# Two dense tiles summed in PSUM over all rounds, first U products ahead of the gate store, last LayerNorm in six groups

## Chip, core and metric

The kernel runs on one core of a Trainium2 chip. The metric is device time in microseconds, the median of three runs. Its engines are named PE (matrix products), DVE (vector), ACT (scalar functions, here mostly copies that round fp32 to fp32r), POOL (issues indirect gathers) and SP (issues all other DMAs). All keep their own program order and meet at semaphores.

## What is computed

```python
def encoder_layer(x, ...):                 # 256 prompt + 1024 sample tokens, D = 1024
    ...                                    # projections, differential attention, Fourier mixing
    x = layer_norm(ALPHA * x + mix, ln1_g, ln1_b)
    x = layer_norm(ALPHA * x + peer(x, wq, subkeys, u, v), ln2_g, ln2_b)

def peer(x, wq, subkeys, u, v):            # per token: 8 heads x 16 of 16384 experts
    q = x @ wq; sc = q . subkeys           # two halves of 128 keys
    best, eidx = top16(top16(sc[0]) + top16(sc[1]))
    g = softmax(best)
    act = gelu(x . u[eidx]); coef = g * act
    return sum_k coef * v[eidx]
```

## The kernel before

The ten tiles of 128 tokens go through the PEER layer in two ways. **Gathered tiles** (5: two of the prompt, three of the sample, `NG_P`, `NG_S`): POOL gathers the 128 chosen rows of U, then of V, of each tile, one indirect DMA of 512 KB per slot, and DVE multiplies each row in (L1786 for U, L1797 for V). **Dense tiles** (5, `ND`, the last five of the sample): the gates are spread over all 16384 experts, stored to memory, and PE computes the layer for all experts, 128 chunks of 128 experts. Four chunks make a **round**; there are 32 rounds, 0 to 31, and they take the program's second half. Chunk `c` uses U buffer `c % 3`.

In a round PE first computes the U products of its four chunks (`activations`, L1335, 48 matmuls of 320 columns each, into twin0 for even and twin1 for odd chunks), then the V sums of the five dense tiles (`sums`, L1346, 24 matmuls of 512 columns per tile). fp32 is split into a rounded high and a low part, hence three products each. ACT makes the high parts and the gelu, DVE the low parts (`u_lo` L1577, `v_lo` L1583, `lo_part` L1825) and the multiplication by the gates (`gated_part`). The sums of tile 0 to 4 go to the PSUM tensors

```python
acc = [twin[2], twin[3], twin[0], twin[1], twin[2]]
```

and after each round DVE adds each of the five to the tile in SBUF (`add`, L1832).

DVE is the engine whose order is written out by hand. A string gives it for each round: `p` is the addition of tile 4 of the round before, `1` is one item, `g0` to `g3` and `l0` to `l3` are the gate product and low part of the round's chunks, `u3` to `u6` the low parts of the U chunks three to six ahead, `v0` to `v3` those of V, `a0` to `a3` the additions, `*` all items that are left:

```python
DVE_ORDER = ("p 1 1 1 1 1 1 g0 1 l0 1 1 1 u3 g1 v0 l1 1 1 v1 g2 v2 l2 v3 u4 1 1 g3 1 l3 1 u5 1 1 u6 1 1 "
             "a0 a1 1 1 a2 1 1 1 a3 *")
```

An item is one gathered row of the three gathered sample tiles (768 rows, two halves of 128 per tile, `items_of`, some 21 to 26 a round), or in rounds 0 to 4 and 6 to 11 one of 35 pieces per tile of the top-16 search for the last two of those tiles (6 or 7 a round, `looks`). Their scores lie in memory (`held_scores`) and are loaded to `look_sb` by SP, the second 1 MB at the start of round 6 (`load_held`), behind the round's four loads of V. At the start of round 6, 17 and 27 DVE turns U dot products into coefficients (`coefficients`), at the end of round 11, 21 and 31 it merges the two partial sums of a tile (`merge`), and ACT copies the next tile's rows to `xcur`. The gathered rows have a ring of five buffers for the first tile and eight afterwards.

PE's loop holds three rounds and runs ten times; two rounds follow it. After round 31 DVE takes the LayerNorm statistics of the eight sample tiles, ACT one square root for all, and DVE two passes per tile (L1409, L1411); SP stores each finished tile.

Ahead of round 0, SP stores the spread gates of the last dense tile in two halves of 4 MB. The first half frees the buffer of U chunk 0, the second one lies under buffers of the gathered tiles. Both are read back from memory by chunk (`load_gates`).

## Time and profile before

| | us |
|---|---|
| median of 3 runs | 3519.7 (3517.49 to 3522.6) |
| profiled execution | 3513.76 |
| its span, first to last instruction | 3512.0 |
| PE busy | 3006.5 (86%) |
| DVE busy | 3026.5 (86%) |
| POOL busy | 1951.7 (56%) |
| ACT busy | 952.8 (27%) |

The clock granted to PE is 0.937 of full speed over the span. Busy time is an average over stages that are bound by different engines, so the 32 rounds are looked at one stretch at a time: they begin at 1658.5 us of the span and PE ends them at 3474.3. A round begins where the last V sum of the round before ends; this is also where SP issues the four loads of V.

### The profile page before, as it was taken

What the parts mean: (1) busy time and instruction counts of PE and PEld (TensorE: products, weight loads), DVE (VectorE), ACT (ScalarE), POOL (GpSimd) and SP (SyncE); (2) the same over time, 40 slices, a digit from 0 to 9 for tenths busy, and PEclk for the clock granted to TensorE, in tenths of its full rate; (3) what the DMA queues carried; (4) which work ended last, traced back from release to release, by engine and by line L of the source; (5) the groups of instructions that cost most, each with busy time, mean ns of one, the idle gap of its engine ahead of it and who ended that gap; (6) DMA issues with size and microseconds to landing.
All of it is one profiled execution on the core that took longest, in us unless ns stands there. A gap on an engine that the chain in (4) does not pass through costs nothing.

```text
span 3512.0 us, 44656 instructions
## 1 busy us (share of the span) xinstructions
PE 3006.5 (86%) x15310; PEld 2402.0 (68%) x15310; DVE 3026.5 (86%) x5625; ACT 952.8 (27%) x1604; POOL 1951.7 (56%) x1628
## 2 busy tenths in 40 slices
PE   8899994877995017876999999999999999999995
PEld 5454442554484016665998888888989899998985
DVE  5359789998998998884999899989898999989999
ACT  1310011563011008775213121212222122222211
POOL 0005777433566618894444554557666667666662
PEclk9799997999997559998999999999999999999998
DMA  8108999546999704558887888889999899999995
GB/s 272 46 31 291 376 399 394 165 132 231 315 351 401 310 0 96 121 121 235 288 290 274 323 282 300 276 297 348 339 333 351 318 351 343 344 341 334 355 322 201
DMA packets 449500, 956.86 MB, mean 272 GB/s; under 512 B 193648, under 2 KB 220400, under 8 KB 448752
## 3 DMA queue, kind: packets, MB, share of 16 engines
q0 software_dynamic: 184320, 671.17, 52.9%
q1 hardware_dynamic: 264944, 282.56, 24.1%
q8 instruction: 146, 2.39, 0.3%
q14 instruction: 90, 0.74, 0.1%
HBM read 902.24 MB, written 51.38 MB: 272 GB/s over the span
## 4 chain that ended last, share of the span: by engine, by line
PE 40%; DVE 8%; DMA 4%; issue 3%; ACT 0%; POOL 0%; SPq 0%; DVEq 0%; POOLq 0%; ACTq 0%
PE twin L1335 20%; PE twin L1346 19%; DVE peer_sb L1797 2%; DVE xln L1797 1%; DMA spread_gates<-big 1%; DVE vl_sb L1583 1%; DVE ul_sb L1577 1%; DMA spread_gates<-wbuf 1%; DMA xln<-in_pv,idx_sb 1%; DVE gate_sb L1820 1%; DVE xln L1832 1%; DMA peer_sb<-in_pv,idx_sb 1%; PE twin L1304 0%; DVE al_sb L1825 0%; DMA look_sb<-held_scores 0%
## 5 line engine op out<-in xcount | busy, mean ns | idle before, releaser
L1335 PE MATMUL twin<-xh_sb,uh_sb 128*128 128x320 f32 x2048 | 471.9, 312 | 52.0 <-DVE ul_sb L1577 43.8
L1335 PE MATMUL twin<-xl_sb,uh_sb 128*128 128x320 f32 x2048 | 469.5, 311 | 0.0
L1335 PE MATMUL twin<-xh_sb,ul_sb 128*128 128x320 f32 x2048 | 468.9, 310 | 0.0
L709 POOL DMA_INDIRECT late_sb<-in_pv,idx_sb x212 | 306.3, 1445 | 181.2 <-DVE xln L1797 65.1
L1346 PE MATMUL twin<-vh_sb,ah_sb 128*128 128x512 f32 x1280 | 395.8, 391 | 7.1 <-issue 6.7
L1346 PE MATMUL twin<-vl_sb,ah_sb 128*128 128x512 f32 x1280 | 394.9, 390 | 0.0
L1346 PE MATMUL twin<-vh_sb,al_sb 128*128 128x512 f32 x1280 | 394.6, 390 | 0.0
L709 POOL DMA_INDIRECT late_sb<-in_pu,idx_sb x210 | 293.9, 1400 | 170.5 <-DVE big L1786 111.5
L1335 PEld LDWEIGHTS twin<-xh_sb,uh_sb 128*128 128x128 f32 x2048 | 344.9, 189 | 60.0 <-issue 58.1
L1335 PEld LDWEIGHTS twin<-xl_sb,uh_sb 128*128 128x128 f32 x2048 | 344.5, 189 | 0.0
L1335 PEld LDWEIGHTS twin<-xh_sb,ul_sb 128*128 128x128 f32 x2048 | 344.1, 189 | 0.0
L683 POOL TENSOR_SCALAR big<-small,big 128x128 f32<-128x128 f32 x288 | 258.0, 906 | 118.5 <-ACT big L722 89.2
L722 ACT ACTIVATE gate_sb<-twin 128x640 f32<-128x640 f32 x128 | 88.8, 694 | 745.2 <-PE twin L1335 744.8
L631 POOL DMA_INDIRECT big<-in_pv,idx_sb x184 | 187.8, 1021 | 168.6 <-issue 57.0
L1346 PEld LDWEIGHTS twin<-vh_sb,ah_sb 128*128 128x128 f32 x1280 | 238.0, 188 | 58.3 <-issue 11.8
L1346 PEld LDWEIGHTS twin<-vh_sb,al_sb 128*128 128x128 f32 x1280 | 240.4, 188 | 50.3
L1346 PEld LDWEIGHTS twin<-vl_sb,ah_sb 128*128 128x128 f32 x1280 | 240.4, 188 | 50.3
L1786 DVE CUSTOM_DVE_ANT_0 late_sb<-late_sb,peer_sb 128x1024 f32<-128x1024 f32 x210 | 251.2, 1220 | 18.8 <-DMA late_sb<-in_pu,idx_sb 18.7
L709 POOL DMA_INDIRECT xln<-in_pv,idx_sb x114 | 170.8, 1499 | 104.9 <-DVE peer_sb L1797 44.9
L722 ACT ACTIVATE big<-twin 128x512 f32<-128x512 f32 (+1 forms) x226 | 126.5, 589 | 356.7 <-PE twin L1079 113.0
L709 POOL DMA_INDIRECT xln<-in_pu,idx_sb x116 | 161.5, 1392 | 108.3 <-DVE big L1786 78.7
L1832 DVE TENSOR_TENSOR xln<-xln,twin 128x1024 f32<-128x1024 f32 x160 | 191.6, 1214 | 32.9 <-PE twin L1346 30.3
(264 smaller groups left out, 6306.3 us busy)
## 6 DMA issues: line engine op xcount, KB each, us to landing
u_raw<-in_ut SPq DMA_DIRECT2D x128, 512.0 KB, 7.2
v_raw<-in_pv SPq DMA_DIRECT2D x128, 512.0 KB, 9.0
spread_gates<-wbuf SPq DMA_DIRECT2D x5, 4096.0 KB, 20.9
spread_gates<-big SPq DMA_DIRECT2D x5, 4096.0 KB, 20.8
gate_sb<-spread_gates SPq DMA_DIRECT2D x64, 320.0 KB, 6.2
big<-spread_gates SPq DMA_DIRECT2D x64, 320.0 KB, 5.0
wbuf<-in_dft_sample SPq DMA_DIRECT2D x4, 2048.0 KB, 19.2
xln<-in_x SPq DMA_DIRECT2D x10, 512.0 KB, 7.7
```

What stands on the lines that cost most here:

```text
L631: pool.indirect_dma_start(row_p(n), None, (pu, pv)[v], bass.IndirectOffsetOnAxis(ap=idx[:, t, c:c + 1], axis=0))\
L683: last = pool.tensor_scalar(hot[:, 0, 4 * (b % 2) + k, :], iota_row, slot_t[:, 0, t:t + 1], slot_t[:, 2, t:t + 1], ALU.is_equal, ALU.mult)
L709: pool.indirect_dma_start(ring[k], None, (pu, pv)[v], bass.IndirectOffsetOnAxis(ap=idx[:, NG_P + g, c:c + 1], axis=0))\
L722: return nc.scalar.activation(dst, src, func, **kw)
L1335: last = nc.tensor.matmul(act_psum[e % 2][:, h, 0:HN], lhs[k_u][:, k, :], rhs[:, k, h * HN:(h + 1) * HN], start=(k == 0 and rhs is xh and ...
L1346: last = nc.tensor.matmul(acc[t][:, 512 * h:512 * h + 512], lhs[:, e, toks], rhs[:, e, 512 * h:512 * h + 512], start=(e == 0 and n == 0), ...
L1577: nc.vector.tensor_tensor(ul_sb[k][:, :], u_raw[k][:, :], uh_sb[k][:, :].bitcast(F32), ALU.subtract)\
L1583: nc.vector.tensor_tensor(vl[:, e, :], vr[:, e, :], vh[:, e, :].bitcast(F32), ALU.subtract)\
L1786: nc.vector.tensor_tensor_reduce(ring[k], ring[k], xcur, 1.0, 0.0, ALU.mult, ALU.add, act[:, c:c + 1]).then_inc(row_used[k], 1)
L1797: nc.vector.scalar_tensor_tensor(out=into, in0=ring[k], scalar=coef[:, c:c + 1], in1=into, op0=ALU.mult, op1=ALU.add).then_inc(row_used[k], 1)
L1820: nc.vector.tensor_tensor(hid[c % 2], hid[c % 2], g_in_two[c % 2], ALU.mult).then_inc(gated, 1)
L1832: nc.vector.tensor_tensor(xn[:, NG + t, :], xn[:, NG + t, :], acc[t][:, :], ALU.add).then_inc(y_add, 1)
```

## The change

**PSUM.** Dense tiles 0 and 1 keep twin2 and twin3 for all 32 rounds and are added to SBUF once, after round 31 (`add_whole`). Tiles 2, 3, 4 use twin1, twin0, twin1, and are added every round, so a round has three additions for five. PE's order within the sums is other: chunks 0 to 2 for tiles 0 and 1, then tile 2, tile 3, chunk 3 for tiles 0 and 1, then tile 4. **Start.** SP stores the second half of the last gates ahead of the loads of the held scores and V, and ACT no longer waits for that store before it rounds U chunks 0 to 2; the copy to `xcur` waits for it after the first gelu. **Held scores.** The second load moves from behind round 6's loads of V to the end of round 5's loads. **End.** The rows of the last half are dealt out so that round 31 has half as many as rounds 27 to 30. The final LayerNorm goes in six groups of tiles, the first within round 31, each with a square root of its own on ACT; the gain rows go to another buffer.

```diff
-             "a0 a1 1 1 a2 1 1 1 a3 *")
+             "n 1 1 m a0 1 1 1 a1 *")
+WHOLE = 2
+LAST = [*range(NT_P, NG), *(NG + t for t in (2, 3, 0, 1, 4))]
+LAST_PARTS = [(0, 2), (2, 3), (3, 4), (4, 5), (5, 7), (7, 8)]
-        acc = [twin[2], twin[3], twin[0], twin[1], twin[2]]
+        acc = [twin[2], twin[3], twin[1], twin[0], twin[1]]
+        NA = ND - WHOLE
-            ends = [total * (r + 1 - mine[0]) // len(mine) - sum(pieces[mine[0]:r + 1]) for r in mine]
+            share = [2 if r < NR - 1 else 1 for r in mine]
+            ends = [total * sum(share[:r + 1 - mine[0]]) // sum(share) - sum(pieces[mine[0]:r + 1]) for r in mine]
# SP
             load_u(1)
+            store_gates(ND - 1, 1)
             sp.wait_ge(held_out, 16 * NH)
             load_held(0)
             for e in range(ROUND):
                 load_v(0, e)
-            store_gates(ND - 1, 1)
...
                     if q:
                         load_v(q, e)
-                for n in range(1, NH):
-                    if q == HELD_AT[n]:
-                        load_held(n)
                 for k in range(ROUND):
                     if q * ROUND + k + 3 < NK:
                         load_u(q * ROUND + k + 3)
                     if q * ROUND + k + 2 < NK:
                         load_gates(q * ROUND + k + 2)
+                for n in range(1, NH):
+                    if q == HELD_AT[n] - 1:
+                        load_held(n)
# ACT
                 gelu(0)
+                if q == 0:
+                    act_e.wait_ge(g_out[1], 16 * (ND + 1))
+                    load_x(0)
...
-            for m in range(2):
-                act_e.wait_ge(g_out[m], 16 * (ND + 1))
             for c in range(3):
                 u_hi(c)
-                if c == 0:
-                    load_x(0)
# PE
                 if e < 2:
-                    pe.wait_ge(y_add, q * ND + (e + 3))
+                    pe.wait_ge(y_add, q * NA + (ND - 1 + e))
...
+                pe.wait_ge(hid_done, q * ROUND + (ROUND + 2))
+                for t in range(WHOLE, ND - 1):
                     for e in range(ROUND):
+                        if t == WHOLE and e == ROUND - 1:
+                            ready(e)
                         last = part(t, e)
                     last.then_inc(y_mm, 1)
+                for t in range(WHOLE):
+                    last = part(t, ROUND - 1)
+                    if final:
+                        last.then_inc(y_mm, 1)
+                pe.wait_ge(y_add, q * NA + (ND + 1))
                 for e in range(ROUND):
+                    last = part(ND - 1, e)
+                last.then_inc(y_mm, 1)
...
+            peer_round(0, 0, first=True)
+            with pe.Fori(0, (NR - 2) // U_SLOTS) as i:
+                for j in range(1, U_SLOTS + 1):
                     peer_round(i * U_SLOTS + j, j)
+            peer_round(NR - 1, NR - 1, final=True)
# DVE, after the rounds
-            dve.wait_ge(merged, NG_S)
-            for t in range(NT_P, NG):
-                ln_stats(t)
-            for t in range(ND):
-                if t == ND - 1:
-                    add(NR - 1, t)
-                dve.wait_ge(y_add, ND * NR + t + 1)
-                ln_stats(NG + t)
-            ln_apply(5, NT_P, NT, y_done, 2, 64, gains_s)
+            for n in range(1, len(LAST_PARTS)):
+                last_part(n)
+                last_rows(n)
```

DVE around the end of a round without search pieces (round 18; `big` holds the coefficients, L1797 is a row multiplied in, L1832 an addition out of PSUM). Before:

```order
L1797 SCALAR_TENSOR_TENSOR peer_sb<-late_sb,big,peer_sb 128x1024
L1832 TENSOR_TENSOR xln<-xln,twin 128x1024 x2
L1797 SCALAR_TENSOR_TENSOR xln<-peer_sb,big,xln 128x1024
L1797 SCALAR_TENSOR_TENSOR peer_sb<-xln,big,peer_sb 128x1024
L1832 TENSOR_TENSOR xln<-xln,twin 128x1024
L1797 SCALAR_TENSOR_TENSOR xln<-xln,big 128x1024
L1797 SCALAR_TENSOR_TENSOR peer_sb<-late_sb,big,peer_sb 128x1024
L1797 SCALAR_TENSOR_TENSOR xln<-late_sb,big,xln 128x1024
L1832 TENSOR_TENSOR xln<-xln,twin 128x1024
L1797 SCALAR_TENSOR_TENSOR peer_sb<-late_sb,big,peer_sb 128x1024
L1832 TENSOR_TENSOR xln<-xln,twin 128x1024
```

The same place now (L1809 is a row, L1845 an addition):

```order
L1809 SCALAR_TENSOR_TENSOR peer_sb<-xln,big,peer_sb 128x1024
L1845 TENSOR_TENSOR xln<-xln,twin 128x1024
L1809 SCALAR_TENSOR_TENSOR xln<-xln,big 128x1024
L1809 SCALAR_TENSOR_TENSOR peer_sb<-late_sb,big,peer_sb 128x1024
L1809 SCALAR_TENSOR_TENSOR xln<-late_sb,big,xln 128x1024
L1845 TENSOR_TENSOR xln<-xln,twin 128x1024
L1809 SCALAR_TENSOR_TENSOR peer_sb<-late_sb,big,peer_sb 128x1024
L1845 TENSOR_TENSOR xln<-xln,twin 128x1024
```

Two of the additions are gone and the first that is left stands two rows later.

SP ahead of round 0 (`big` is the second half of the gates). Before:

```order
L523 DMA spread_gates<-wbuf 128x128x64
L535 DMA u_raw_71<-in_ut 128x1024
L535 DMA u_raw_72<-in_ut 128x1024
L550 DMA look_sb<-held_scores 128x2048
L545 DMA v_raw<-in_pv 128x1024 x4
L523 DMA spread_gates<-big 128x128x64
L540 DMA gate_sb<-spread_gates 128x640
L540 DMA big<-spread_gates 128x640
L535 DMA u_raw_73<-in_ut 128x1024
```

Now:

```order
L531 DMA spread_gates<-wbuf 128x128x64
L543 DMA u_raw_71<-in_ut 128x1024
L543 DMA u_raw_72<-in_ut 128x1024
L531 DMA spread_gates<-big 128x128x64
L558 DMA look_sb<-held_scores 128x2048
L553 DMA v_raw<-in_pv 128x1024 x4
L548 DMA gate_sb<-spread_gates 128x640
L548 DMA big<-spread_gates 128x640
L543 DMA u_raw_73<-in_ut 128x1024
```

The store stands ahead of 3 MB of loads; U chunk 2 still stands behind all of them.

## Rows read from the trace of the kernel before

**Rows 1.** Busy time by stretch: us, then busy time of each engine, clock, DMA share, GB/s.

```profile
1716.10:1997.20 281.10, 278.25 (x1560) 252.65 (x1558) 260.37 (x484) 68.54 (x83) 130.09 (x105) 1.00 0.83 294
1997.20:2063.50 66.30, 57.94 (x314) 53.02 (x315) 55.80 (x97) 13.44 (x17) 33.70 (x24) 0.95 0.83 291
2063.50:2350.60 287.10, 279.55 (x1561) 252.53 (x1559) 265.75 (x387) 68.08 (x83) 150.87 (x104) 1.00 0.82 288
2233.90:2292.50 58.60, 56.12 (x314) 50.51 (x314) 53.20 (x65) 15.88 (x19) 28.29 (x21) 1.00 0.81 281
2350.60:2415.10 64.50, 57.81 (x314) 52.88 (x315) 53.06 (x74) 14.30 (x17) 43.90 (x33) 0.95 0.92 339
2415.10:3419.00 1003.90, 999.72 (x5618) 911.84 (x5618) 921.13 (x1076) 240.95 (x291) 683.45 (x460) 1.00 0.93 340
3474.30:3512.00 37.70, 0.02 (x1) 0.00 (x0) 33.21 (x42) 0.21 (x1) 0.00 (x0) 0.56 0.27 111
```

**Rows 2.** The chain that ended last: start us, us, what.

```profile
1604.41 20.88 DMA spread_gates<-wbuf
...
1628.65 27.06 DMA spread_gates<-big
...
1688.80 27.23 PE twin L1346 x120
1716.03 28.16 PE twin L1335 x192
```

**Rows 3.** Timeline of PE: start us, us, operation, in brackets the idle time before it.

```profile
1658.47 0.90 PE L1335 MATMUL twin<-xh_sb,uh_sb 128*128 128x320 f32 x2 [29.44 <-DVE ul_sb L1577]
...
2026.94 0.87 PE L1335 MATMUL twin<-xh_sb,uh_sb 128*128 128x320 f32 x2 [7.64 <-DVE ul_sb L1577]
...
2157.16 0.70 PE L1346 MATMUL twin<-vh_sb,ah_sb 128*128 128x512 f32 x2 [0.84 <-issue]
...
2378.65 0.87 PE L1335 MATMUL twin<-xh_sb,uh_sb 128*128 128x320 f32 x2 [6.69 <-DVE ul_sb L1577]
```

**Rows 4.** Timeline of DVE, rounds 7 to 12: additions out of PSUM.

```profile
2063.86 1.21 DVE L1832 TENSOR_TENSOR xln<-xln,twin 128x1024 f32<-128x1024 f32 x1
...
2281.35 2.34 DVE L1832 TENSOR_TENSOR xln<-xln,twin 128x1024 f32<-128x1024 f32 x2
...
2291.46 1.22 DVE L1832 TENSOR_TENSOR xln<-xln,twin 128x1024 f32<-128x1024 f32 x1
...
2354.95 1.22 DVE L1832 TENSOR_TENSOR xln<-xln,twin 128x1024 f32<-128x1024 f32 x1 [1.12 <-ACT peer_sb L722]
```

**Rows 5.** Timelines of ACT and DVE in round 0.

```profile
1663.33 1.06 ACT L722 ACTIVATE uh_sb<-u_raw 128x1024 fp32r<-128x1024 f32 x1 [4.51 <-DMA u_raw<-in_ut]
1664.41 1.28 ACT L722 ACT_TABLE_LOAD   x1
...
1665.57 1.22 DVE L1786 CUSTOM_DVE_ANT_0 peer_sb<-peer_sb 128x1024 f32<-128x1024 f32 x1
...
1678.82 1.22 DVE L1577 TENSOR_TENSOR ul_sb<-u_raw,uh_sb 128x1024 fp32r<-128x1024 f32 x1
```

**Rows 6.** Timeline of DVE, round 6.

```profile
2014.57 0.49 DVE L1601 MAX8 look_sb<-look_sb 128x8 f32<-128x128 f32 x2 [4.59 <-DMA look_sb<-held_scores]
```

**Rows 7.** Timelines of POOL and DVE, round 12.

```profile
2353.31 1.33 POOL L709 DMA_INDIRECT peer_sb<-in_pu,idx_sb  x1 [6.67 <-DVE peer_sb L1797]
...
2362.37 1.28 DVE L1786 CUSTOM_DVE_ANT_0 peer_sb<-peer_sb 128x1024 f32<-128x1024 f32 x1 [6.20 <-DMA peer_sb<-in_pu,idx_sb]
```

**Rows 8.** DMA rate of round 28 in 40 slices, GB/s.

```profile
GB/s 307 360 363 375 386 401 401 404 421 420 415 412 401 407 410 409 407 407 408 326 68 111 331 372 385 390 396 401 418 298 377 310 386 225 108 266 202 354 375 258
```

**Rows 9.** Timeline of DVE, end of the program.

```profile
3486.32 1.42 DVE L1399 BATCH_NORM_STATS2 small<-xln 128x6 f32<-128x512 f32 x2
...
3488.71 1.28 DVE L1409 SCALAR_TENSOR_TENSOR xln<-xln,small,wbuf 128x1024 f32<-128x1024 f32 x1
...
3507.64 1.28 DVE L1411 SCALAR_TENSOR_TENSOR xln<-xln,small,wbuf 128x1024 f32<-128x1024 f32 x1
```

More of the change, by code:

```diff
@@ L386, in build @@
         x_cur = sem("x_cur")
+        wholes = sem("wholes")
         row_in_p = [sem(f"row_in_p{k}") for k in range(RING_P)]
@@ L577, in _ @@
                         load_gates(q * ROUND + k + 2)
-            sp.wait_ge(h_mm, NK - 1)
+                for n in range(1, NH):
+                    if q == HELD_AT[n] - 1:
+                        load_held(n)
+            sp.wait_ge(h_mm, NK - 2)
             for rows, v in zip(gains_s, (ln2_g, ln2_b)):
                 sp.dma_start(rows, v.partition_broadcast(P)).then_inc(gain_in[2], 16)
-            for t in range(NT_P, NT):
-                sp.wait_ge(y_done, t + 1)
+            for n, t in enumerate(LAST):
+                sp.wait_ge(y_done, NT_P + n + 1)
                 sp.dma_start(out[t * P:(t + 1) * P, :], xn[:, t, :]).then_inc(y_out, 16)
@@ L1029, in _ @@
             act_e.wait_ge(started, 1)
-            for m in range(2):
-                act_e.wait_ge(g_out[m], 16 * (ND + 1))
             for c in range(3):
                 u_hi(c)
-                if c == 0:
-                    load_x(0)
             for q in range(NR):
                 peer_round(q)
-            act_e.wait_ge(var_done, 6)
-            nc.scalar.activation(std[:, NT_P:NT], veps[:, NT_P:NT], ACT.Sqrt).then_inc(std_done, 1)
+            for n, (a, b) in enumerate(LAST_PARTS):
+                act_e.wait_ge(var_done, 6 + n)
+                nc.scalar.activation(std[:, NT_P + a:NT_P + b], veps[:, NT_P + a:NT_P + b], ACT.Sqrt).then_inc(std_done, 1)
         @block.tensor
@@ L1321, in _, with activations @@
             pe.wait_ge(xl_ev, 2 * ND)
-            def activations(q, j, e):
-                c, k_u = q * ROUND + e, (j * ROUND + e) % U_SLOTS
+            def activations(q, slot, e):
+                c, k_u = q * ROUND + e, (slot * ROUND + e) % U_SLOTS
                 pe.wait_ge(uh_done, c + 1)
@@ L1338, in activations, with sums @@
                 last.then_inc(h_mm, 1)
-            def sums(q):
+            def sums(q, first, final):
                 def part(t, e):
                     toks = slice(t * P, (t + 1) * P)
+                    begins = e == 0 and (t >= WHOLE or first)
+                    ends = e == ROUND - 1 and (t >= WHOLE or final)
                     for n, (lhs, rhs) in enumerate(((ah, vh), (ah, vl), (al, vh))):
@@ L1347, in part @@
                                 acc[t][:, 512 * h:512 * h + 512], lhs[:, e, toks],
-                                rhs[:, e, 512 * h:512 * h + 512], start=(e == 0 and n == 0),
-                                stop=(e == ROUND - 1 and n == 2))
+                                rhs[:, e, 512 * h:512 * h + 512], start=(begins and n == 0), stop=(ends and n == 2))
                     return last
@@ L1356, in ready @@
                     pe.wait_ge(vl_done, q * ROUND + (e + 1))
-                pe.wait_ge(y_add, q * ND + ND)
-                for t in range(2):
+                for t in range(WHOLE):
                     for e in range(ROUND - 1):
@@ L1869, in peer_round @@
                         add(q, int(what[1]))
+                    elif what == "n":
+                        if q == NR - 1:
+                            last_part(0)
+                    elif what == "m":
+                        if q == NR - 1:
+                            last_rows(0)
                     else:
```

70 lines of the change are left out of this document (48 added, 22 removed).

## The prediction, made before the change was run

> **What bounds the kernel now.** First read the busy time by stretch. The window 2415.1 to 3419.0 us holds rounds 13 to 30, and PE is busy in 999.7 of its 1003.9 us at full clock [rows 1]: PE is the bound there, and DVE, busy for 921, follows it. The chain shows what a round costs PE when nothing stops it: 28.16 us of U products and 27.23 of sums, 55.4 together [rows 2]. The change takes no matmul away, so 32 rounds stay at 1772. Whatever it gains must come out of the places where PE stands, and out of what lies behind its end at 3474.3.
>
> Against 55.4 a round the stretches lose [rows 1]: rounds 1 to 5 281.1 - 276.9 = 4.2; round 6 66.3 - 55.4 = 10.9; rounds 7 to 11 287.1 - 276.9 = 10.2; round 12 64.5 - 55.4 = 9.1; rounds 13 to 30 1003.9 - 997 = 7. In all 41.4 us. The PE timeline says which wait: in rounds 6 and 12 PE stands 7.64 and 6.69 us for the low part of a U chunk that DVE makes, and after either it starts slowly, the first matmul pair at 0.87 us [rows 3]; the windows of these two rounds show a granted clock of 0.95 where the others have 1.00, so a part of them ran at the lower of the two levels, 1.2 GHz for 2.4 [rows 1]. 9.1 less the wait of 6.69 leaves 2.4 us for that, and 10.9 less 7.64 about the same and another 0.8 for the round's edge. In rounds 7 to 11 the waits are short and stand mostly within the sums, where PE wants chunk 3's low part, as the 0.84 at 2157.16 [rows 3]. DVE is the bound there: from the addition at 2063.86 to the one at 2354.95, each the first of its round, five rounds take 291.1 us or 58.2 each [rows 4]. Last, 29.44 us of idle PE ahead of round 0 [rows 3] and 37.7 us behind its end, 33.2 of them busy DVE [rows 1].
>
> **Two additions fewer.** An addition costs DVE 1.13 us (two in a row 2.34, their ends overlap [rows 4]), so a round is 2.26 us shorter for DVE. Where PE is the bound this is worth nothing: DVE then waits longer for PE. In rounds 7 to 11 DVE needs 58.2 - 2.26 = 55.9, against PE's 55.4: five rounds cost 280 for 287, and DVE starts them less late (below). I leave 2.4 of the 10.2 us lost and count **7.8**. In rounds 1 to 5 DVE is hardly late; chunk 3's low part is now wanted three parts of 1.36 us later, which takes the short waits in the sums away. What stays is a wait in round 5 behind gathered rows that land late. I count **3.2** of 4.2.
>
> **New deadlines, the price of it.** Tile 4's addition had a whole round; it now frees twin1 for the next round's second chunk, 7.0 us after the round's start. Tile 3's must be done by the round's start, tile 2's 49.9 us into it, 8.2 us after its sum is done. Take the heaviest round, 10: it starts at 2233.9, additions start at 2281.35 and 2291.46, 47.4 and 57.6 us into it [rows 1, 4]. The first of the new order comes two rows later (2.4 us) and ends at about 47.4 + 2.4 + 1.2 = 51.0, the second at 57.6 - 1.1 = 56.5; DVE began that round 1.5 us late. Without that delay both fall within half a microsecond of their deadlines, 49.5 for 49.9 and 55.0 for 55.4. So round 10 is the tightest, and I take its stall as part of the 2.4 above. The price is nothing below, and where all rounds went like round 10 with 1 us of delay, 1 us for each of 31.
>
> **Held scores.** In round 6 DVE waits 4.59 us for `look_sb` [rows 6], loaded behind V. Asked for at the end of round 5 it lies there in time. DVE then comes to chunk 27's low part 4.6 + 0.8 (one round's saving that is not lost to waiting for PE) earlier, against the 7.64 that PE waits. The two gathered rows ahead of it also share the DMA with 1 MB less. I leave 2.5 of the 10.9, and no stretch at the lower clock: **8.4**. Bounds: 10.9, and 5.4 if only DVE's 5.4 us count and the lower clock stays.
>
> **Round 12.** Ring buffer 0 holds the old tile's last V row and the new tile's first U row. POOL waits 6.67 us for DVE to use the one, issues the other at 2353.31, and DVE waits for it until 2362.37 [rows 7]. The change leaves this chain; it only starts it about a microsecond earlier. **1.4** of 9.1; up to 5 if the gather gets ahead of the loads of V.
>
> **Rounds 13 to 31.** Some 1.3 of the 7 us are waits in the sums that end; the rest stands at the edges of PE's loop, which move from rounds 3, 6, ... to 4, 7, ... and stay ten. Rounds 27 to 30 now take 28.4 rows for 25.6, +3.4 us of DVE less 2.26, covered by the 55.4. The DMA has to bring 28.4 rows, 8 chunks of U and V and 4 of gates, 20.4 MB in 55.4 us = 369 GB/s, where 340 were needed at a busy share of 0.93 [rows 1]. In the first half of round 28 it moves 400 to 421 for some 20 us [rows 8], so I take 0.8 us for this, between nothing and 6. Together **0.5**. The Trainium skill (DMA: Bandwidth & Descriptors, Bandwidth) gives about 358 GB/s as what the memory yields to one core; by that the four rounds would take 57.0 us each, 6.5 in all. The row of round 28 stands above that figure, so the sum does not use it.
>
> **The start.** PE could start after U chunk 0's low part. PE last worked at 1658.47 - 29.44 = 1629.0 [rows 3], on the dense tiles' transposes. ACT and DVE finish these, DVE scales five tiles and makes the low part: seven operations of about a microsecond. So PE starts near 1636 for 1658.47, 22 us earlier. But it is stopped by the third chunk. U chunk 2 is issued only when the store has landed, and now 3 MB of held scores and V stand between. The store takes 20.9 us alone; issued at 1628.65 behind those 3 MB it took 27.1 [rows 2], so what stands behind others on SP's queue waits for them. Now issued five DMA issues of about 0.5 us earlier, at 1626.2, and after the rest of 1 MB of U, it lands near 1650. The 4.2 MB behind it (held scores, V, two chunks of gates, U chunk 2) at the 400 GB/s that round 28 shows [rows 8] land near 1660, for 1663.3 [rows 5]. ACT rounds in order: chunk 2 (1.06), its table load (1.28) [rows 5], the gelu (about 0.7), then `xcur` (a copy like that of chunk 2, 1.04), so DVE starts its rows near 1664.1 where it started at 1665.57. Chunk 3's low part then ends at 1678.5 for 1680.0, and PE's fourth chunk waits for it. PE does the third chunk meanwhile, but it has stood for about 10 us ahead of it and stands 6 ahead of the fourth, and what rounds 6 and 12 lose to the lower clock after such a wait, some 2 us, comes off again. **1.3** of the 22, between -1.5 and 4. If U chunk 2 could pass V it would land near 1653 and the start gain up to 4. The Trainium skill (DMA: Bandwidth & Descriptors, Queues, rings and completion order) states that each DMA engine takes the descriptors of one ring in their order, so by it U chunk 2 cannot pass V, as the 27.1 us have it too.
>
> **The end.** Let E be PE's end. The last row is finished at 3508.92 = E + 34.6 [rows 9]. From a tile's first statistics to the first pass over rows are 3488.71 - 3486.32 = 2.39 us: 1.42 for the two statistics, about 0.3 for joining them, 0.69 for the variance, ACT's square root and the reciprocal. Two passes take (3508.92 - 3488.71) / 8 = 2.53 [rows 9]. A group of one tile is thus 4.9 us. Now the first two tiles are done within round 31, which has 14 rows for 26. DVE adds tile 3 by E - 6.9 and merges by E - 5.6; three groups of one end at E + 9.1; tiles 0 and 1 (two additions of 1.25, two statistics of 1.70, 0.69, 5.0) at E + 20.7; tile 4 (1.25, 2.39, 2.6) at E + 26.9. The last store follows as before. 34.6 - 26.9 = **7.7**. Each group pays the 0.69 for itself; five of them are in this path for one before.
>
> **Sum.** 1.3 + 3.2 + 8.4 + 7.8 + 1.4 + 0.5 + 7.7 = 30.3 us. The profiled execution's 3513.76 becomes 3483.5; the median of the runs lies 5.9 above it, and 3519.7 becomes 3489.4.
>
> **Rivals.**
> *More comes back.* PE starts 22 us earlier and keeps a good part, and round 12's gather gets ahead of V: 10 us more, 3479. For it: DVE is ahead by up to 2.3 us at round 12. Against: DVE's order puts ten items ahead of chunk 3's low part, and they start with `xcur`, which ACT makes after U chunk 2.
> *The savings of DVE go into waiting for rows.* With five ring buffers a row is asked for when the one five back is used, and DVE already waits for them at the start of rounds. Then rounds 6 to 12 keep two thirds of their loss of 30: 10 us less, 3500.
> *Slower.* The deadline of tile 3 at the round's start. DVE meets it in light rounds at about 49 to 53 us of 55.4. If rows come so late that DVE ends it at 56.7, PE stands 1.3 us in each of 31 rounds, 40 us, which eats the 30 and 10 more: 3530. It decides from 1 us a round on. Against: a round with its rows in time has 2 us to spare.
> *No change.* Half of that stall, or a DMA at its limit in 27 to 30 and a start that is later: 3515 to 3525. For the gain at the end alone (7.7) is above what can be told.
>
> **From the chances to the numbers.** Forecast 0.62, more 0.12, less 0.18, no change 0.04, slower 0.04. A measurement of this kernel tells about 0.2%, 7 us, from no change. The forecast's own range is 3482 to 3497; with the first two rivals 3477 to 3503. Faster 0.92, same 0.04, slower 0.04.
>
> **What the changed profile would show.** PE's first U product near 1636, a wait of 8 to 11 us ahead of the third chunk and one ahead of the fourth, round 1 starting near 1715. Round 6 below 60 us with no wait for `look_sb`. Rounds 7 to 11 at 55.4 to 56.5. Round 12 still above 60, with the same 6 us wait for a gathered row. In rounds 13 to 30 a longer wait of DVE ahead of the first addition of a round. The last row 27 us after PE's end. Wrong would make it: waits of PE ahead of the first chunk of a round (tile 3) or ahead of tile 4's sum, or a round above 56 in 27 to 30.

## The result, and the profile after

The changed kernel is faster, but by less than half of the forecast: 3502.6 us median of 11 runs (3494.7 to 3510.4), and 3514.8 for 11 runs of the kernel before beside them. The ratio is 0.9974, interval 0.9962 to 0.9986, so 5 to 13 us are gained, where 30.3 were forecast. Its profiled execution took 3510.4 us with a span of 3508.6, at the upper end of its runs. A second execution of the same kernel, profiled later, is therefore read beside it (ratio then 0.9976, 0.9965 to 0.9988; span 3505.0).

The busy time by stretch, which answers to [rows 1]. Columns: us, then the busy time of PE, PE's weight loads, DVE, ACT and POOL, granted clock, DMA share, GB/s. The stretches are rounds 1 to 5, 6, 7 to 11, 12, 13 to 30:

```profile
1721.37:1998.39 277.02, 277.02 (x1562) 253.33 (x1561) 248.44 (x471) 69.51 (x83) 138.20 (x105) 1.00 0.86 301
1998.39:2059.18 60.79, 57.13 (x312) 51.85 (x310) 53.89 (x96) 13.44 (x17) 31.24 (x25) 0.97 0.84 299
2059.18:2338.33 279.15, 277.45 (x1562) 253.62 (x1563) 256.16 (x377) 69.59 (x83) 140.60 (x103) 1.00 0.83 295
2338.33:2400.80 62.47, 57.24 (x312) 51.96 (x310) 49.74 (x71) 14.30 (x17) 47.91 (x33) 0.95 0.92 344
2400.80:3421.84 1021.04, 1002.92 (x5618) 915.01 (x5619) 894.40 (x1050) 240.37 (x291) 682.60 (x470) 1.00 0.92 339
```

Set against the 281.1, 66.3, 287.1, 64.5 and 1003.9 of [rows 1], the first twelve rounds gained 4.1, 5.5, 7.9 and 2.1 us, and the eighteen rounds in which PE was thought safe lost 17.2. DVE did save its time there (894.4 busy for 921.1), but PE got nothing of it.

All the runs can be laid side by side in this way. Each line of this table is one profiled execution, and two executions of the same kernel ("changed" and "changed, again") differ by 9 us in rounds 13 to 30, so a few us in one cell prove little. "Start" counts from the issue of U chunks 0 and 1, because what lies ahead of it differs by up to 9 us between executions (the issue stands at 1621.9 to 1630.5); "end" is what lies behind PE's last matmul.

| kernel | start | rounds 1-5 | 6 | 7-11 | 12 | 13-26 | 27-30 | 31 | end | span |
|---|---|---|---|---|---|---|---|---|---|---|
| before | 90.8 | 281.1 | 66.3 | 287.1 | 64.5 | 780.1 | 223.7 | 55.3 | 37.7 | 3512.0 |
| changed | 95.7 | 277.0 | 60.8 | 279.2 | 62.5 | 789.7 | 231.4 | 57.2 | 29.6 | 3508.6 |
| changed, again | 96.0 | 277.9 | 60.4 | 279.4 | 62.7 | 785.5 | 226.8 | 56.1 | 29.6 | 3505.0 |
| V split | 95.8 | 279.8 | 57.7 | 278.0 | 63.8 | 779.9 | 225.1 | 55.3 | 29.6 | 3491.5 |
| U chunk 2 first | 85.7 | 278.1 | 61.0 | 279.3 | 63.9 | 785.7 | 231.7 | 56.8 | 29.6 | 3493.8 |
| even share | 95.7 | 277.3 | 59.8 | 281.8 | 63.1 | 787.6 | 222.8 | 56.8 | 36.8 | 3506.5 |
| old start | 90.7 | 278.5 | 58.0 | 284.8 | 63.2 | 790.2 | 231.2 | 56.4 | 29.6 | 3507.7 |
| low part earlier | 92.8 | 278.8 | 60.1 | 280.0 | 60.9 | 788.0 | 225.6 | 56.4 | 29.5 | 3499.0 |
| whole tiles only | 90.9 | 277.9 | 66.0 | 282.5 | 63.0 | 781.4 | 225.8 | 55.3 | 36.8 | 3504.9 |
| both load edits | 85.2 | 279.8 | 57.9 | 278.0 | 63.5 | 786.2 | 223.3 | 55.3 | 29.5 | 3485.6 |
| both, long loop | 85.8 | 278.8 | 59.0 | 276.9 | 61.7 | 777.3 | 221.5 | 55.3 | 29.6 | 3470.2 |
| before, V split | 90.6 | 280.9 | 64.1 | 285.4 | 65.5 | 786.5 | 226.3 | 55.3 | 37.2 | 3519.7 |
| before, loop peeled | 90.7 | 279.2 | 68.6 | 284.9 | 63.2 | 784.6 | 222.0 | 55.3 | 37.5 | 3514.3 |
| before, long loop | 91.2 | 282.6 | 68.8 | 286.2 | 62.0 | 778.8 | 222.3 | 55.3 | 37.2 | 3509.1 |

**The start.** SP's own timeline of the changed kernel: start us, duration, operation.

```profile
1625.70 0.83 SPq L543 DMA_DIRECT2D u_raw<-in_ut  x2
1626.58 0.43 SPq L531 DMA_DIRECT2D spread_gates<-big  x1
1627.06 20.19 SPq L558 DMA_DIRECT2D look_sb<-held_scores  x1
1647.29 2.27 SPq L553 DMA_DIRECT2D v_raw<-in_pv  x4
1649.60 0.46 SPq L548 DMA_DIRECT2D gate_sb<-spread_gates  x1
1650.11 0.44 SPq L548 DMA_DIRECT2D big<-spread_gates  x1
1650.59 0.98 SPq L543 DMA_DIRECT2D u_raw<-in_ut  x2
```

The line to look at is the third. The issue of the load behind the store takes 20.19 us, where such an issue took 0.43 in the kernel before: SP stood until the store was nearly through (it landed at 1648.4). So the held scores and V were asked for only from 1647 on, and U chunk 2, behind them, at 1650.6. The DMA was hardly idle for it. The same columns as above, for the time of that issue and for the time from the first gathered row that POOL asked for to the landing of U chunk 2:

```profile
1627.06:1647.29 20.23, 12.82 (x79) 12.62 (x78) 8.61 (x13) 3.55 (x6) 0.00 (x0) 0.83 1.02 250
1649.55:1666.36 16.81, 0.99 (x7) 0.72 (x5) 0.00 (x0) 0.00 (x0) 4.82 (x5) 0.66 1.02 412
```

The DMA's share is 1.02 in both, and 0.90 in the 2.3 us between them. In the second it moved 6.9 MB: 4.3 of SP's loads and 2.6 of five gathered rows, whose buffers the store had set free. What came of it on ACT, DVE and PE (the last column is the idle time ahead and what ended it), for [rows 3, 5] of before:

```profile
1666.38 1.06 ACT L730 ACTIVATE uh_sb<-u_raw 128x1024 fp32r<-128x1024 f32 x1 [33.99 <-DMA u_raw<-in_ut]
1670.44 1.23 DVE L1798 CUSTOM_DVE_ANT_0 peer_sb<-peer_sb 128x1024 f32<-128x1024 f32 x1 [1.74 <-ACT peer_sb L730]
1634.90 0.87 PE L1343 MATMUL twin<-xh_sb,uh_sb 128*128 128x320 f32 x2 [7.41 <-issue]
1669.60 0.87 PE L1343 MATMUL twin<-xh_sb,uh_sb 128*128 128x320 f32 x2 [19.06 <-ACT gate_sb L730]
```

PE starts at 1634.9, 23.6 us earlier than before (22 were forecast), but it stands 19.1 us ahead of the third chunk and 5.5 more ahead of the fourth, and DVE's rows begin 4.9 us later than before.

**Rounds 13 to 30.** Where PE waited in them (us in total, times, longest), the changed kernel:

```profile
PE twin L1343 <- issue: 11.6, 10, 3.0
PE twin L1343 <- DVE ul_sb L1589: 3.6, 1, 3.6
PE twin L1343 <- DVE xln L1845: 1.5, 1, 1.5
PE twin L1343 <- ACT gate_sb L730: 1.5, 1, 1.5
```

The same view of the kernel before has 3.9 us in six waits:

```profile
PE twin L1335 <- issue: 2.9, 4, 1.4
PE twin L1346 <- issue: 1.0, 2, 0.6
```

The timeline places them. (PE's next matmul ordinarily starts 0.16 us before the last one ends; the sums here and below count each wait against that, so they come out a little above the times in brackets.) Some stand 21 to 25 us into a round, ahead of the fourth U product, the largest at 3386.03 in round 30; they sum to 11.7 us in rounds 15 to 17 and 27 to 30 (second execution: 5.7). The others stand at the first product of rounds 13, 16, 19, 22, 25 and 28, where PE's loop turns, in what is called an edge of the loop here; they sum to 8.6 us (second execution: 7.4; before, at its own edges: 3.1). One of each kind:

```profile
3386.03 0.87 PE L1343 MATMUL twin<-xh_sb,uh_sb 128*128 128x320 f32 x2 [3.60 <-DVE ul_sb L1589]
2744.80 0.56 PE L1343 MATMUL twin<-xh_sb,uh_sb 128*128 128x320 f32 x2 [2.96 <-issue]
```

The waits are not the whole loss: PE's own busy time rose by 3.2 us (1002.9 for 999.7). Behind the waits of 1.9 us in round 17 and 3.6 us in round 30 the granted clock was at its lower level for a stretch, so that these two rounds have 57.2 and 56.9 us of busy PE for 55.4. Round 17:

```profile
2627.42:2686.47 59.05, 57.16 (x314) 52.23 (x314) 48.48 (x44) 13.25 (x16) 39.06 (x29) 0.97 0.95 348
```

Behind the 3.0 us at the edge of round 19 it stayed at 1.00.

Why the fourth product is late is read from DVE and the DMA between 7 and 21 us into round 30, before and after:

```profile
3370.59:3384.59 14.00, 14.00 (x98) 14.00 (x97) 11.86 (x13) 6.63 (x8) 7.87 (x7) 1.00 1.03 413
```

```profile
3368.35:3382.35 14.00, 14.00 (x97) 13.82 (x95) 9.55 (x9) 4.00 (x6) 6.93 (x8) 1.00 1.03 411
```

In both the DMA is full (share 1.03, 413 and 411 GB/s), and DVE works only 11.9 and 9.6 of the 14 us: it stands for gathered rows, one after the other. It is no feature of this round or of the change: in the kernel before, averaged over rounds 13 to 26, the DMA's share is 1.02, 1.03 and 1.02 in the windows from 7 to 14, 14 to 21 and 21 to 28 us into a round (413, 408 and 404 GB/s), and DVE is busy for 86, 69 and 100% of them. SP asks for 2 MB of V at the start of a round, which ACT wants from 18 us on, and U chunk 3 and the rows stand beside it. The average over a round (339 GB/s, share 0.92) hides that.

The fourth product comes 21.1 us into a round, and the low part it needs ended 18.8 us into it on average before, at the latest 21.0. In the changed kernel it ended at 20.0 on average and 24.6 at the latest (second execution: 18.4 and 23.3). In six of the seven rounds with such a wait DVE works through the gathered rows right up to that low part, and PE starts 0.1 us behind it; in round 15 it is the U chunk itself that lands late, at 19.8.

**The end.** The last tile (additions at 3487.8, 3490.8 and 3499.4, then the last normalisation), which answers to [rows 9]; PE's last matmul ends at 3479.0:

```profile
3487.82 1.21 DVE L1850 TENSOR_TENSOR xln<-xln,twin 128x1024 f32<-128x1024 f32 x1
3499.40 1.21 DVE L1845 TENSOR_TENSOR xln<-xln,twin 128x1024 f32<-128x1024 f32 x1
3504.29 1.28 DVE L1935 SCALAR_TENSOR_TENSOR xln<-xln,small,big 128x1024 f32<-128x1024 f32 x1
```

The last row is finished at 3505.6, 26.6 us behind PE; the forecast was 26.9, before it was 34.6.

### The profile page after: what moved, and what is told of

The parts are those of the page before. It is cut to its first block, busy times and chain, and to the rows that moved or that the text cites. A ratio compares the mean times of both kernels' runs of the same rounds, so it can differ in the third digit from the quotient of the medians.

```text
span 3508.6 us, 44487 instructions
## 1 busy us (share of the span) xinstructions
PE 3011.8 (86%) x15310; PEld 2410.1 (69%) x15310; DVE 2959.8 (84%) x5573; ACT 956.0 (27%) x1609; POOL 1935.3 (55%) x1628
## 4 chain that ended last, share of the span: by engine, by line
PE 40%; DMA 5%; issue 4%; DVE 4%; POOL 1%; SPq 1%; ACT 0%; POOLq 0%; DVEq 0%; ACTq 0%
PE twin L1356 21%; PE twin L1343 19%; DMA xln<-in_pv,idx_sb 1%; DMA late_sb<-in_pv,idx_sb 1%; DMA u_raw<-in_ut 1%; DMA spread_gates<-wbuf 1%; SPq L558 1%; DMA late_sb<-in_pu,idx_sb 1%; PE twin L1312 0%; POOL late_sb L717 0%; DVE xln L1809 0%; DVE ul_sb L1589 0%; DVE peer_sb L1809 0%; DVE vl_sb L1595 0%; DVE xln L1798 0%
## 5 line engine op out<-in xcount | busy, mean ns | idle before, releaser
L717 POOL DMA_INDIRECT late_sb<-in_pu,idx_sb x210 | 305.4, 1454 | 173.4 <-DVE big L1798 116.2
L717 POOL DMA_INDIRECT late_sb<-in_pv,idx_sb x212 | 293.3, 1383 | 174.5 <-DVE xln L1809 62.4
L639 POOL DMA_INDIRECT big<-in_pv,idx_sb x184 | 189.5, 1030 | 169.1 <-issue 56.9
L717 POOL DMA_INDIRECT xln<-in_pv,idx_sb x114 | 165.7, 1453 | 118.8 <-DVE peer_sb L1809 55.4
L1312 PE MATMUL twin<-big 128*128 128x128 f32 x1280 | 193.4, 298 | 24.6 <-POOL big L691 17.1
## 6 DMA issues: line engine op xcount, KB each, us to landing
wbuf<-in_dft_sample SPq DMA_DIRECT2D x4, 2048.0 KB, 19.8
```

Source lines behind the costliest of these rows:

```text
L639: pool.indirect_dma_start(row_p(n), None, (pu, pv)[v], bass.IndirectOffsetOnAxis(ap=idx[:, t, c:c + 1], axis=0))\
L717: pool.indirect_dma_start(ring[k], None, (pu, pv)[v], bass.IndirectOffsetOnAxis(ap=idx[:, NG_P + g, c:c + 1], axis=0))\
L1312: last = nc.tensor.matmul(bank(6 + b % 2)[:, k * P:(k + 1) * P], hot[:, 0, r, :], hot[:, 1, r, :], start=True, stop=True)
```

## The experiments

Each was timed beside the kernel before on the same chip; ratios are to that. A table line above belongs to each.

**V split.** V chunks 2 and 3 behind the round's first U chunk.

```
 for q in range(NR):
-    for e in range(ROUND):
+    for e in range(2):
         if q:
             load_v(q, e)
     for k in range(ROUND):
         if q * ROUND + k + 3 < NK:
             load_u(q * ROUND + k + 3)
+        if k == 0 and q:
+            for e in (2, 3):
+                load_v(q, e)
```

> The changed kernel, with the loads of V chunks 2 and 3 of each round asked for behind the round's U chunk instead of ahead of it. Theory: in rounds 13 to 30 the gathered rows and the U chunk of a round's fourth product share the DMA with 2 MB of V in the round's first 20 us (400 to 418 GB/s in round 30), so the low part that PE wants at 21 us is late; with 1 MB of V out of the way the 17 us by which rounds 13 to 30 became longer (1021.0 for 1003.9) fall to 8 or less, and the kernel is 7 to 12 us faster than the changed one. Rival (the bytes of a whole round are too many, in whatever order): rounds 13 to 30 stay within 4 us of 1021. Second rival (the lost time stands at the edges of PE's loop): the stalls at 21 to 24 us into a round are small beside those at its start, and stay.

Measured 3496.4 us, ratio 0.9946 (0.9929 to 0.9964). Rounds 13 to 30 take 1005.1 us. No wait of over 0.3 us is left within any of them; 5.9 us remain at the edges of the loop. The same 14 us of round 30, where DVE now works 13.2 for 9.6 at the same 410 GB/s:

```profile
3358.20:3372.20 14.00, 14.00 (x97) 14.00 (x97) 13.15 (x14) 6.63 (x8) 8.38 (x7) 1.00 1.03 410
```

DVE's waits for gathered rows in rounds 13 to 30 fell to 3.2 us, from 46.5 and 27.7 in the two executions of the changed kernel (27.5 before), and the low part of the fourth U chunk ended at 16.5 on average. So the waits within the rounds came from the order of the loads, not from the bytes of a round. The gain over the changed kernel, 0.9974 to 0.9946, is about 10 us; in rounds 13 to 30 it is 16 us against the first execution and 7 against the second. The second rival was right on the part at the edges.

**U chunk 2 first.**

```
 store_gates(ND - 1, 1)
+sp.wait_ge(started, 1)
+load_u(2)
 sp.wait_ge(held_out, 16 * NH)
 load_held(0)
...
-sp.wait_ge(started, 1)
-load_u(2)
```

> The changed kernel, with U chunk 2 asked for right behind the last store of gates, ahead of the held scores and V. Theory: the start lost what it should have gained because SP stood 20.2 us on the issue behind the store, so that everything behind the store was asked for at 1647 and U chunk 2, last of 4 MB, landed at 1666; asked for first it lands at about 1651, DVE's first row starts near 1657 where it started at 1670.4, and round 1 starts 9 to 14 us earlier than at 1721.4. Rival (the gathered rows, asked for at 1649.6, wait behind 4 MB of other loads anyway): DVE's first rows come only at 1664 or later and round 1 starts less than 5 us earlier.

Measured 3496.6 us, ratio 0.9948 (0.9931 to 0.9965). SP's and ACT's rows:

```profile
1628.33 15.08 SPq L543 DMA_DIRECT2D u_raw<-in_ut  x1
1643.45 0.44 SPq L558 DMA_DIRECT2D look_sb<-held_scores  x1
1647.04 1.06 ACT L730 ACTIVATE uh_sb<-u_raw 128x1024 fp32r<-128x1024 f32 x1 [16.70 <-DMA u_raw<-in_ut]
1670.58 0.87 PE L1343 MATMUL twin<-xh_sb,uh_sb 128*128 128x320 f32 x2 [13.05 <-DVE ul_sb L1589]
```

SP stands behind the store again, for 15.1 us, but now on the issue of U chunk 2, which has landed at 1647.0. DVE's first row comes at 1653.9. The start is 85.7 us for 95.7: 10.0 us won, 5.1 against before. Round 1 itself starts 13.8 us earlier, of which 3.8 lie ahead of the start and are the execution's. Its place in SP's queue was the cost, not the time for which SP stood: SP stood nearly as long here. PE now waits 13.1 us ahead of the fourth chunk.

**Even share.** `share = [1 for r in mine]`, in place of 2 and, for the last round, 1.

> The changed kernel, with the rows of the last tile spread evenly again (25.6 in each of rounds 27 to 31, for 28.4 and 14.2). Theory: rounds 27 to 30, 231.4 us for 223.8 before, fall by 5 to 8 us, since fewer rows want the DMA at the start of a round; the rows moved into round 31 cost 11 x 1.22 = 14 us of DVE, of which 3 are hidden by its waits there, so what lies behind PE's end grows by about 11, and the kernel is 3 to 6 us slower than the changed one. Rival (the new deadlines of the additions, not the rows, make these rounds long): rounds 27 to 30 stay within 2 us, and the kernel is 11 us slower.

Measured 3510.9 us, ratio 0.9982 (0.9971 to 0.9993). Rounds 27 to 30 took 222.8 us, 8.6 and 4.0 less than in the two executions of the changed kernel, and the end 36.8 for 29.6. The rows moved forward buy 7.2 us at the end and cost 4 to 9 in rounds 27 to 30, as long as the loads are bunched. The waits at 21 us are all but gone (0.5 us in brackets) from rounds 15 to 17 as well, whose rows this edit leaves alone, so there they come and go with the execution. With V split they take 225.1 and 223.3 us with all 28.4 rows, and only round 28, which begins at an edge of the loop, is above 55.4.

**Old start.** The order of the store and ACT's waits as before.

```
# SP
-store_gates(ND - 1, 1)
 sp.wait_ge(held_out, 16 * NH)
 load_held(0)
 for e in range(ROUND):
     load_v(0, e)
+store_gates(ND - 1, 1)
...
# ACT
 gelu(0)
-if q == 0:
-    act_e.wait_ge(g_out[1], 16 * (ND + 1))
-    load_x(0)
...
+for m in range(2):
+    act_e.wait_ge(g_out[m], 16 * (ND + 1))
 for c in range(3):
     u_hi(c)
+    if c == 0:
+        load_x(0)
```

> The changed kernel with the start as it was: the last store of gates behind the held scores and V, and ScalarE's first conversion behind that store. Theory: the moved store makes the start worse, so round 1 starts at about 1716 for 1721.4 and the kernel is 5 us faster than the changed one. Rival (the later start is a difference between two executions, not of the order): round 1 starts at 1720 or later, or the kernel's time is the same. Forecast as it stood: it is 1 us slower.

Measured 3503.5 us, ratio 0.9966 (0.9954 to 0.9978). The start is 90.7 us, 5.0 less than in the changed kernel and the same as before. The ratio improves by 0.0008 (3 us), within what its interval can tell, so the 5 us are shown by the trace of the start alone; rounds 7 to 11 gave them back here (284.8).

**Both edits of the loads.**

The diffs of "V split" and "U chunk 2 first" together.

> The changed kernel with both edits of the loads: U chunk 2 right behind the last store of gates, and V chunks 2 and 3 of a round behind its U chunk. If the two losses (13.8 us at the start, 15.9 in rounds 13 to 30, each from its own run) are separate they add up: round 1 starts near 1708, rounds 13 to 30 take 1003 to 1007, the span is 3474 to 3481 and the time 30 us or more below the kernel before. Rival (an earlier start only moves the wait to round 12's gathers, where buffer 0 is handed on): round 12 becomes longer by 5 us or more and the sum is at most 20 us below the changed kernel's 3508.6.

Measured 3485.7 us, ratio 0.9921 (0.9904 to 0.9938), 25 us below before beside it, where 30 or more were expected. The start is 85.2, and within rounds 13 to 30 there is no wait of over 0.3 us, so both losses are gone at once. But the edges now cost 10.5 us in these rounds, for 5.9 with V split alone, and the span came out at 3485.6 instead of 3474 to 3481; 3.8 of the 13.8 us counted on for the start had lain ahead of it. Round 12 did not grow, so the rival fell.

**Both, and the long loop.**

```
-with pe.Fori(0, (NR - 2) // U_SLOTS) as i:
-    for j in range(1, U_SLOTS + 1):
-        peer_round(i * U_SLOTS + j, j)
+with pe.Fori(0, 2) as i:
+    for j in range(1, 5 * U_SLOTS + 1):
+        peer_round(i * (5 * U_SLOTS) + j, j)
```

> The same, with PE's loop of ten times three rounds written as two times fifteen, so that it has an edge at round 16 alone instead of at 4, 7, ... 28. Theory (PE waits at the loop's edge for its instructions, which come by DMA, 16 KB in one packet beside the loads): the 0.4 to 3.1 us lost at the starts of rounds 13, 19, 22, 25 and 28 are gone and the kernel is 4 to 8 us faster than with both edits alone. Rival (PE stands there for data, or the fetch has to be paid wherever the instructions lie): the same sum is lost, at these starts or elsewhere, and the time is the same within 3 us.

Measured 3473.4 us, ratio 0.9891 (0.9875 to 0.9906): 12.3 us below both edits alone on the same chip, where 4 to 8 were expected, and 37 below before. One wait is left in rounds 13 to 30, at the one edge, round 16:

```profile
PE twin L1346 <- DVE xln L1848: 1.7, 1, 1.7
```

Both kernels' rounds 27 to 30, with both edits and then with the long loop too:

```profile
3177.41:3400.72 223.31, 221.79 (x1250) 202.64 (x1249) 209.84 (x189) 53.70 (x64) 161.12 (x112) 1.00 0.97 361
```

```profile
3163.76:3385.28 221.52, 221.52 (x1250) 202.73 (x1249) 209.76 (x189) 53.51 (x64) 156.53 (x111) 1.00 0.96 360
```

The second is 4 x 55.4 us exactly: PE never stands. So the releasers given for the stalls at edges ("issue", or DVE's addition of tile 4, which the first product does not need) are not their cause: the loop's edge is. The DMA of these rounds also carries a queue of instructions. With ten edges, six of them in rounds 13 to 30, and with one, over these rounds (packets, MB, share):

```profile
q8 instruction: 53, 0.87, 0.3%
```

```profile
q8 instruction: 47, 0.77, 0.3%
```

Six packets of 16 KB fewer go with the stalls, as the theory of a fetch would have it. That PE waits for just these isn't shown, and their number does not go with the length of the stalls: the kernel before has 57 in the same rounds and 3.1 us of stalls, the changed one 53 and 8.6.

**Before, loop peeled.** The shape of PE's loop alone.

```
+peer_round(0, 0)
-with pe.Fori(0, NR // U_SLOTS) as i:
-    for j in range(U_SLOTS):
+with pe.Fori(0, (NR - 2) // U_SLOTS) as i:
+    for j in range(1, U_SLOTS + 1):
         peer_round(i * U_SLOTS + j, j)
-for j in range(NR % U_SLOTS):
-    peer_round(NR - NR % U_SLOTS + j, j)
+peer_round(NR - 1, NR - 1)
```

> The kernel before, with the shape of PE's loop alone changed as in the changed kernel: round 0 and round 31 apart, the loop over rounds 1 to 30, its edges at 4, 7, ... 28 instead of 3, 6, ... 30. Forecast's step: the edges stay as they are, nothing is lost. Rival: the stalls at edges in rounds 13 to 28 grow from 3 us in all towards the 8.6 of the changed kernel, so the loop's shape costs 5 us there.

Measured 3508.5 us, ratio 0.999 (0.9978 to 1.0002). The edges in rounds 13 to 28 sum to 4.6 us for 3.1. The rival gets 1.5 of its 5.5 us, so in this one execution most of the growth is not the loop's shape.

**Low part earlier.** In DVE's order `1 1 1 u3 g1` became `1 u3 1 1 g1`.

> The changed kernel, with the low part of a round's fourth U chunk two gathered rows earlier in DVE's order. If in rounds 15 to 17 and 27 to 31 it is the rows ahead of it that make the low part late (each waits 0.5 to 3 us for its landing), it comes 2.5 us earlier and 8 to 12 of the 13.9 us lost at 21 to 25 us into these rounds are gone, 5 us or more off the time. If the U chunk itself lands late, DVE stands for it at the earlier place and at most 3 us are gained, or the rows behind it are later and something is lost. Nothing is expected at the starts of rounds in either case.

Measured 3499.2 us, ratio 0.9964 (0.9952 to 0.9976). Waits of PE 21 to 25 us into rounds 13 to 31 fell to 0.7 us, but new ones stand at 31 to 32 us, 5.9 us in eight rounds, for the low part of the third gelu. The wait moved to the next thing that DVE makes behind the same late rows. The 3.5 us by which the ratio improves (0.9974 to 0.9964; 5 or more were expected) are within what the intervals can tell; 2.9 of them may be the start, which is 92.8 us here for 95.7.

**Whole tiles only.** What is left of the change is its first edit: old start, the held scores asked for in round 6 again, and

```
-LAST_PARTS = [(0, 2), (2, 3), (3, 4), (4, 5), (5, 7), (7, 8)]
+LAST_PARTS = [(0, 8)]
-             "n 1 1 m a0 1 1 1 a1 *")
+             "1 1 a0 1 1 1 a1 *")
...
-share = [2 if r < NR - 1 else 1 for r in mine]
+share = [1 for r in mine]
```

> The kernel before with the first edit alone: two dense tiles' sums kept in PSUM, the new order of sums and the loop that goes with it. Start, held scores, share of rows and the end in one group stand as before. If the stretches add up as the other runs have them: round 1 at 1716, rounds 1 to 5 at 277 to 279, round 6 between 58 and 64, rounds 7 to 11 at 279 to 282, rounds 13 to 30 at 1008 to 1012 (longer than the 1003.9 of before, shorter than 1021), and 2 to 3 us more behind PE's end for two additions; in all 0 to 8 us below before. Rival (the rows of 27 to 30 alone made 13 to 30 longer): rounds 13 to 26 stay at 780, and the kernel is 8 to 12 us faster.

Measured 3512.4 us, ratio 0.9992 (0.998 to 1.0004). Rounds 1 to 5 have the changed kernel's time (277.9), and rounds 7 to 11 have 4.6 of its 7.8 us of gain (282.5), so that much is this edit's; where the rest comes from isn't shown. Round 6 stays at 66.0, above what was expected: it gains nothing without the held scores. Rounds 13 to 30 take 1007.2 us (781.4 and 225.8), 3.4 more than before. By itself the edit is worth nothing that can be told. PE waits 21 to 25 us into a round here too, 4.8 us in rounds 17, 26 and 27, and not once in the kernel before, so these waits do not need the bunched rows of the last half. The rival stood for rounds 13 to 26 in this execution (781.4 for 780.1), but not for the whole.

**Before, V split.** The first experiment's edit on the kernel before.

> The kernel before, with V chunks 2 and 3 of a round asked for behind its U chunk. In rounds 13 to 30 before loses only 1.8 + 0.5 us inside rounds, though its DMA too is full there from 7 to 28 us. If late data cost only what DVE's lateness does not cover, at most 3 us are gained in rounds 13 to 30 and 1 to 6 in all. Rival (DVE gets its idle time back, 3 to 6 us a round, and finishes the DVE-bound rounds 7 to 11 earlier): these five rounds fall from 287 by 5 us or more, and the kernel is 8 us or more faster.

Measured 3516.4 us, ratio 0.9993 (0.9983 to 1.0003), no difference. Waits within rounds 13 to 30 fell from 2.3 to 1.3 us, but those at the edges rose from 3.1 to 11.0, the largest now this:

```profile
3203.84 0.56 PE L1338 MATMUL twin<-xh_sb,uh_sb 128*128 128x320 f32 x2 [2.97 <-issue]
```

Rounds 7 to 11 gain 1.7 us, so the rival fell. Late rows cost the kernel before nothing that can be told: its low part was still in time. That the edges grow with half of V out of their way also speaks against a fetch that is held up by V.

**Before, long loop.** Rounds 0 and 31 apart as in "before, loop peeled", and rounds 1 to 30 as two times fifteen.

> The kernel before, with PE's loop as two times fifteen rounds. Its edges lose 0.4 to 1.5 us each where they lose anything, 5.3 us over the whole run (rounds 6, 9, 18, 24, 27). Without them 3 to 5 us are gained. Rival (in the DVE-bound rounds 6 and 9 PE waits for DVE anyway, and the stalls in its loop only take the place of those waits): 1 to 3 us. In the changed kernel with both edits of the loads the same edit gave 12 to 15 us.

Measured 3511.4 us, ratio 0.9982 (0.9971 to 0.9992), 3 to 10 us (3 to 5 were expected). In rounds 13 to 30 no wait is left at a round's start, 1001.1 us for 1003.9. The edges were already a cost before the change, though a smaller one.

**The changed kernel again.**

> The changed kernel once more, unaltered, beside the others of this call. If its profiled execution (3510.4 us, 8 above the median of its runs) was an outlier in one stretch, that stretch is 5 us or more shorter here; if the stretches are those of the code, rounds 13 to 30 come out at 1016 to 1022 again, round 1 at 1720 to 1722, and the time at 0.997 of before.

Measured 3507.9 us beside 3516.9 for before, ratio 0.9976. The start is 96.0 for 95.7; the 5 us by which round 1 starts later, at 1726.5, lie ahead of the start. Rounds 13 to 30 took 1012.3 us, not 1016 to 1022: 9 us of the first profile's loss in them were of that execution. Against the one execution of the kernel before, the two lose 8 and 17 us there; what the code loses on average can't be told closer from three traces.

## Why the forecast was wrong

Step by step, with both executions of the changed kernel:

- **Two additions fewer** (7.8 and 3.2 forecast): 7.9 and 7.7 in rounds 7 to 11, 4.1 and 3.2 in rounds 1 to 5. Right in size; that it was the additions alone is shown for rounds 1 to 5 and for 4.6 us of the others.
- **New deadlines**, counted at nothing: right. Outside the loop's edges no round starts with a wait. The first addition of rounds 1 to 30 begins 42 to 53 us into its round, and the one of tile 3 ends 0.9 us or more ahead of the next round. The slower rival's mechanism didn't occur.
- **Held scores** (8.4): 5.5 and 5.9, a mis-sized term. The wait for `look_sb` is gone, and without the edit the round stays at 66.0, but PE still stands 3.6 and 3.3 us ahead of the fourth product, and the clock falls to 0.97, where 2.5 us were left for both. With V split the round takes 57.7 to 59.0; but the old start has 58.0 too, so it isn't settled that V makes the rest.
- **Round 12** (1.4): 2.1 and 1.9. Right.
- **The end** (7.7): 8.1, with 26.6 us to the last row for 26.9. Right.
- **The start** (1.3): it lost 4.9 and 5.2. The step that failed is "The 4.2 MB behind it ... land near 1660". The store did land in time, at 1648.4 for the forecast's 1650. But the 4.2 MB were not alone behind it: five gathered rows (2.6 MB), free to be asked for once the store had landed, shared the DMA, a term that the sum left out. 4.2 MB take 10.5 us at the step's own 400 GB/s, 6.8 MB take 17, and U chunk 2 landed at 1666.4, 6.4 us later than forecast; DVE's rows began at 1670.4 for 1664.1. That SP stood for 20 us was not foreseen either, but with the DMA full meanwhile it explains little of this. The Trainium skill (DMA: Bandwidth & Descriptors, Queues, rings and completion order) has it that the descriptors of one ring are taken in their order; the trace agrees, as U chunk 2 landed behind V when asked for behind it, and at 1647.0, ahead of the held scores and V, when asked for first.
- **Rounds 13 to 31** (0.5): they lost 19.1 and 9.3 against before, where a gain of 0.5 was forecast; this is the main miss. The step took "PE is the bound there" from a busy share of the whole round and the DMA's need as an average over 55.4 us. But from 7 to 28 us into a round the DMA was full before the change already, and PE's fourth product hung on what DVE makes behind late rows, with 2.3 us to spare on average and 0.1 in the worst round. 28.4 rows a round cost 4 to 9 us for the 0.8 counted. And the loop's edges, taken as fixed at their price of before (5.7 us by the step's own reading, of which 3.1 are at edges), rose to 8.6 and 7.4 us. The prediction's own sign of being wrong, a round above 56 us in 27 to 30, came up: rounds 28 to 30 took 57.8, 57.1 and 60.5. Its remark that DVE would wait longer for PE ahead of an addition came true too, 55.1 us for 30.3, and was no help to PE.

The sum, in the second execution: -5.2 + 3.2 + 5.9 + 7.7 + 1.9 - 9.3 + 8.1 = 12.3, near what the medians say (12.2 and 8.9); in the first, -4.9 + 4.1 + 5.5 + 7.9 + 2.1 - 19.1 + 8.1 = 3.7.

The rival that came nearest in time, savings that go into waiting for rows at 3500, did so by luck. Its mechanism is for rounds 6 to 12, and there DVE's waits for gathered rows fell, from 33 to 24 and 22 us, and the gain was kept. Late rows did hurt in rounds 13 to 30, where it did not look.

The Trainium skill's 358 GB/s for one core (DMA: Bandwidth & Descriptors, Bandwidth) would have made rounds 27 to 30 6.5 us longer, by the estimate in the prediction. The kernel with both load edits and the long loop moved 360 GB/s on average over them with no loss, and round 30 of the changed kernel held 411 for 14 us, so that limit was not met here; the price it gave lies beside the 5.3 and 9.9 lost (226.8 and 231.4 less 4 x 55.4 = 221.5) only by chance.

Two things stay open. One is why the change made the low part of the fourth U chunk late in some rounds (15 to 17 among them) that have no more rows than before, when DVE had 2.3 us less to do in each; the whole-tiles run shows that the first edit brings such waits, but not how. The other is what sets the length of a stall at an edge of the loop. Over rounds 13 to 30 the edges cost 3.1 us before and 4.6 with the loop peeled, 4.5 to 10.5 in the nine executions with whole tiles and ten edges, and 11.0 in the kernel before with V split. They went with the edges, but neither DVE's additions nor the loads of V explain their size.

## What to carry to other kernels

Before calling a stretch bound by one engine, cut one round of it into pieces: a DMA at a share of 0.92 on average was full for 21 of each round's 55 us, and the engine with 8% to spare had as little as 0.1 us of it at the one point where PE waited for it. When a transfer is moved ahead of others on a queue, price the queue behind it, not the transfer, add what other queues will ask for once it has landed, and ask first for what is wanted first. An edge of an engine's loop is a term of its own; writing the loop longer was worth about 5 us (3 to 10) in the kernel before, and 12 where the other waits were gone.
